# Scale and shift of three layer norms by tokens for token tile 1, with its transposes inside the next chunk's products

## The chip, the cores and the metric

The kernel runs on one core of a Trainium2 chip, as one program that is written engine by engine with its semaphores by hand. The metric is the device time of one execution in microseconds (us), the median of three runs. The profile is of one further execution.

## What is computed

Two blocks of two layers each, one after the other, on 256 tokens of width 1024 in fp32. The first block is of the RMS-norm kind (grouped, dilated and latent attention, squared-relu MLPs). The second is the one that matters here: after each mixer and after each gated feed-forward stage it normalises the sum.

```python
ALPHA = (2.0 * DEPTH) ** 0.25          # DEPTH = 2
def layer_norm(x, g, b):
    mu = x.mean(-1, keepdims=True)
    var = jnp.square(x - mu).mean(-1, keepdims=True)
    return (x - mu) * lax.rsqrt(var + 1e-5) * g + b

def second_block(x, ...):
    for layer in range(2):
        y = even_mixer(x, ...) if layer % 2 == 0 else odd_mixer(x, ...)
        x = layer_norm(ALPHA * x + y, ln1_g[layer], ln1_b[layer])
        f = conv_ffn(x, ...)   # up, causal conv over 3 tokens, silu(gate) * val, down
        x = layer_norm(ALPHA * x + f, ln2_g[layer], ln2_b[layer])
    return x
```

## The kernel before

**Weights.** All weight matrices lie in one stream of 185 chunks of 128x2048 (1 MB). SyncE loads chunk c into one of three `raw` buffers, ScalarE rounds it to `w_hi` (the function `cut`, line 1139), GpSimd forms the rest `w_lo = raw - w_hi` in four parts (line 2436), TensorE uses it up; `w_hi` and `w_lo` have four slots. ScalarE's cuts run three chunks ahead of the products (`AHEAD`). Each matmul in fp32 accuracy is three passes, hi x hi, lo x hi and hi x lo (`three`, lines 288 to 290); in `dense_beside` the activations' hi and lo parts lie side by side, so that a pair of matmuls of 512 and 256 columns (lines 336 and 338) does it.

**Activations.** `xs` holds the input of the next stage with features on the partitions: eight tiles of 128 features x 256 tokens, hi (`xs_hi`) and lo (`xs_lo`). They are handled as four pairs of feature tiles, n = 0 to 3. The last product of a mixer or feed-forward stage comes out with tokens on the partitions instead, in two token tiles t = 0 and 1 and two feature halves.

**A layer norm** (`norm(i)`, i = 5 to 8; 5, 6 and 7 are followed by a further stage, 8 is the last) begins with tokens on the partitions. VectorE adds the residual and takes the statistics (`piece`, lines 1728 to 1741). ScalarE takes the root (1224), VectorE the reciprocal and the offset (1746, 1747). Then (x - mean) / deviation is written to `h`, by ScalarE (1237) and for half of tile 1 by VectorE (1787). TensorE transposes `h` into four PSUM banks, the "turn" banks, two feature tiles and both token tiles in each (`turned`, 409). There the features are on the partitions, and gain and shift, a column of 128 values each, are applied to whole banks: by VectorE for pairs 0 and 1 (1798), by ScalarE for pairs 2 and 3 (`affine`, 1247). ScalarE rounds each bank to `xs_hi` (`high`, 1256), VectorE forms `xs_lo` (`rest`, 1658). The order of pairs is `PAIRS = (0, 2, 1, 3)` on all engines, and `TILES` is the matching order of feature tiles in the first chunk of the next stage. After the last pair ScalarE rounds one weight chunk.

The order of TensorE at such a place is: last products of tile 1, eight transposes of tile 0, eight transposes of tile 1, then the next stage's first chunk, which waits for the pairs one by one. The next stage is `fup0` after norm 5, the one-tile chunk `dt` after norm 6, and `fup1` after norm 7.

`h` is also the residual of the next norm and so needs gain and shift too. That is done later, by tokens: the rows of gain and shift are broadcast to all partitions by a DMA into `arena` (`load_rows`, line 1293), and `rows_applied(i, t)` multiplies and adds them for both token tiles (lines 1815 and 1816), between chunks 5 and 7 of the gated stage, or between the convolution chunks of the odd mixer. In `gated` a chunk of the `up` product passes `fold` on VectorE (1823), a tap on ScalarE (1303), four taps on VectorE (1877), and gating. Norm 8 already uses the broadcast rows by tokens.

Of the kernel before, what the change touches and what calls it, by code (L numbers as in the profile page):

```python
# [17 lines left out]
ACT = mybir.ActivationFunctionType  # L18
ALU = mybir.AluOpType
# [17 lines left out]
PAIRS = (0, 2, 1, 3)  # L37
TILES = (0, 1, 4, 5, 2, 3, 6, 7)
# [34 lines left out]
def build(nc, x, stream, params, consts, onehot, logc, relb, evb_row, ln_rows, pool_w, pool_mat, vec_row, vec_scratch, out):  # L73
    with ExitStack() as ctx:
# [87 lines left out]
        ln_g, ln_b = (arena[:, 13824 + 1024 * n:14848 + 1024 * n].rearrange("p (k f) -> p k f", f=P) for n in range(2))  # L162
# [114 lines left out]
        def _(pe):  # L277
# [14 lines left out]
            def dense(name, rows, first=0, tiles=2, wait=None, pairs=False, tiles_in=tuple(range(8)), between=lambda i: None,  # L292
                      after=lambda i: None, src=(xs_hi, xs_lo)):
# [6 lines left out]
                for i in range(first, rows):  # L300
# [23 lines left out]
            def dense_beside(name, rows, first=0, wait=None, tiles_in=tuple(range(8))):  # L324

                for i in range(first, rows):
# [5 lines left out]
                    for j, k in order:  # L332
                        if stepwise and j == 0 and k % 2 == 0:
# [59 lines left out]

            def turned(i):

                for t in range(TT):
                    for n in PAIRS:
                        if t == 0:
                            claim(pe, ("turn", i, n))
                        if n == 3:  # L400
                            evacuated(pe, last_piece(i, 1, t))
                        elif t == 1 and n == 2:
                            pe.wait_ge(S("normed_dve"), i - 4)
                        else:
                            pe.wait_ge(S("normed_act"), 5 * (i - 5) + (PAIRS.index(n) + 1 if t == 0 else n + 4))
                        o = bank[made[("turn", i, n)][0]]
                        for j in range(2):
                            k = 2 * n + j
                            last = nc.tensor.transpose(o[:, j * T + t * P:j * T + (t + 1) * P], h[:, k, t * P:(t + 1) * P], eye)
                        if t == 1:  # L410
                            filled(last, ("turn", i, n))
# [605 lines left out]
            dense_beside("fup0", 22, wait="n5", tiles_in=TILES)  # L1017
# [4 lines left out]
            dense("dt", 1, wait="n6", tiles=1, pairs=True, tiles_in=TILES)  # L1022
# [1682 lines left out]
```

## Time and profile before

| | |
|---|---|
| median of three runs | 1254.53 us (1253.94 to 1255.34) |
| the profiled execution's own time | 1252.82 us |
| its span, from the first to the last instruction | 1251.0 us |
| TensorE busy | 1201.8 us, 96% |
| GpSimd busy | 949.1 us, 76% |
| ScalarE busy | 674.3 us, 54% |
| VectorE busy | 603.2 us, 48% |
| mean granted TensorE clock | 0.979 of 2.4 GHz |

The time is that of the device; the span leaves out what lies before the first and after the last instruction, 1.8 us. PE is TensorE's matmuls, PEld its weight loads, DVE VectorE, ACT ScalarE, POOL GpSimd, and SPq and ACTq the queues of DMA issues. In a timeline a row is one instruction, or a few alike (xN) merged, and the brackets hold the idle time of that engine ahead of it and who ended it. Starts count from the span's start.

### The profile page before, as it was taken

The numbers are of one execution on the slowest core, as the hardware profiler recorded it, in microseconds if no ns is written. First come the engines' busy times: TensorE is split into PE (matmuls) and PEld (weight loads), VectorE is DVE, ScalarE is ACT, GpSimd is POOL, SyncE is SP. The second block draws the span as 40 slices with busy tenths as digits, with TensorE's granted clock in tenths as the row PEclk, the third lists the DMA queues.
The fourth block names the chain that finished last, engine by engine and source line by source line (L and its number), as shares of the span: only waits on it lengthen the run. The fifth ranks groups of instructions, "written<-read, shape, count | busy, mean of one in ns | idle before, by whom it ended". The sixth has DMA issues, their size and how long they took to land.

```text
span 1251.0 us, 20181 instructions
## 1 busy us (share of the span) xinstructions
PE 1201.8 (96%) x7776; PEld 1072.4 (86%) x7776; DVE 603.2 (48%) x1080; ACT 674.3 (54%) x918; POOL 949.1 (76%) x746
## 2 busy tenths in 40 slices
PE   6999999999889999999999998999998998999997
PEld 6989988999768988999978777888887976888885
DVE  4754344001773354001633746877405655777712
ACT  5755555434675555443545256566546655656641
POOL 6855889897816879898676345899896973989984
PEclk9999999999999999999989798999998998999999
DMA  8843445555412445455453214555563441645551
GB/s 302 247 142 135 169 143 197 185 185 200 154 50 102 170 163 200 175 185 188 176 202 108 93 70 150 185 205 202 171 211 134 171 156 68 235 161 211 202 187 49
DMA packets 33132, 207.51 MB, mean 166 GB/s; under 512 B 3432, under 2 KB 7656, under 8 KB 8728
## 3 DMA queue, kind: packets, MB, share of 16 engines
q1 hardware_dynamic: 29728, 198.17, 44.7%
q10 hardware_dynamic: 3320, 8.14, 2.0%
q8 instruction: 62, 1.02, 0.3%
q14 instruction: 22, 0.18, 0.0%
HBM read 205.24 MB, written 1.59 MB: 165 GB/s over the span
## 4 chain that ended last, share of the span: by engine, by line
POOL 53%; issue 22%; PE 22%; DVE 2%; ACT 1%; POOLq 0%; DVEq 0%; ACTq 0%
POOL w_lo L2436 53%; PE bank L336 7%; PE bank L288 4%; PE bank L289 3%; PE bank L290 3%; PE bank L338 3%; ACT w_hi L1139 0%; DVE bank L1798 0%; ACT arena L1586 0%; POOLq L2433 0%; DVE stats L1739 0%; PE bank L1046 0%; DVE xs L2379 0%; PE bank L1081 0%; PE bank L1096 0%
## 5 line engine op out<-in xcount | busy, mean ns | idle before, releaser
L2436 POOL TENSOR_TENSOR w_lo<-raw,w_hi 128x512 fp32r<-128x512 f32 x740 | 946.4, 1317 | 284.8 <-ACT w_hi L1139 284.6
L1139 ACT ACTIVATE w_hi<-raw 128x2048 fp32r<-128x2048 f32 x185 | 351.7, 1910 | 168.8 <-PE bank L290 110.4
L336 PE MATMUL bank<-xs,w_hi 128*128 128x512 f32 x1024 | 366.4, 402 | 3.5 <-DVE xs L1658 3.5
L338 PE MATMUL bank<-xs,w_lo 128*128 128x256 f32 x1024 | 289.5, 283 | 0.0
L336 PEld LDWEIGHTS bank<-xs,w_hi 128*128 128x128 f32 x1024 | 194.6, 190 | 52.8 <-issue 4.1
L288 PE MATMUL bank<-hT_hi,w_hi 128*128 128x256 f32 x680 | 194.7, 286 | 2.3 <-issue 1.9
L338 PEld LDWEIGHTS bank<-xs,w_lo 128*128 128x128 f32 x1024 | 195.7, 191 | 0.0
L290 PE MATMUL bank<-hT_hi,w_lo 128*128 128x256 f32 x680 | 192.4, 283 | 0.0
L288 PE MATMUL bank<-xs,w_hi 128*128 128x256 f32 x576 | 169.3, 294 | 3.6 <-DVE xs L1658 2.0
L289 PE MATMUL bank<-xs,w_hi 128*128 128x256 f32 x576 | 166.4, 289 | 0.0
L290 PE MATMUL bank<-xs,w_lo 128*128 128x256 f32 x576 | 166.1, 288 | 0.0
L289 PE MATMUL bank<-hT_lo,w_hi 128*128 128x256 f32 x512 | 145.0, 283 | 0.0
L288 PEld LDWEIGHTS bank<-hT_hi,w_hi 128*128 128x128 f32 x680 | 128.6, 189 | 5.5 <-issue 5.4
L290 PEld LDWEIGHTS bank<-hT_hi,w_lo 128*128 128x128 f32 x680 | 128.6, 189 | 0.0
L288 PEld LDWEIGHTS bank<-xs,w_hi 128*128 128x128 f32 x576 | 113.9, 198 | 8.7 <-issue 7.8
L289 PEld LDWEIGHTS bank<-xs,w_hi 128*128 128x128 f32 x576 | 114.1, 198 | 0.1
L1823 DVE TENSOR_REDUCE tb<-bank 128x256 f32<-128x512 f32 x128 | 82.2, 683 | 66.4 <-PE bank L338 66.3
L290 PEld LDWEIGHTS bank<-xs,w_lo 128*128 128x128 f32 x576 | 113.9, 198 | 0.0
L1877 DVE SCALAR_TENSOR_TENSOR bank<-tb,par,bank 128x254 f32<-128x254 f32 (+1 forms) x176 | 85.8, 488 | 40.4 <-ACT bank L1303 35.8
L289 PEld LDWEIGHTS bank<-hT_lo,w_hi 128*128 128x128 f32 x512 | 96.6, 189 | 0.0
L288 PE MATMUL bank<-w_hi,hT_hi 128*128 128x512 f32 x212 | 84.0, 396 | 0.4 <-POOL w_lo L2436 0.2
L289 PE MATMUL bank<-w_lo,hT_hi 128*128 128x512 f32 x212 | 82.9, 391 | 0.0
(330 smaller groups left out, 1576.0 us busy)
## 6 DMA issues: line engine op xcount, KB each, us to landing
raw<-stream SPq DMA_DIRECT2D x185, 1024.0 KB, 4.8
arena<-ln_rows ACTq DMA_DIRECT2D x4, 1024.0 KB, 5.8
arena<-vec_scratch ACTq DMA_DIRECT2D x8, 256.0 KB, 6.5
con<-consts SPq DMA_DIRECT2D x1, 1288.0 KB
h<-x SPq DMA_DIRECT2D x2, 512.0 KB, 7.4
out<-h SPq DMA_DIRECT2D x4, 256.0 KB, 2.3
con<-pool_mat ACTq DMA_DIRECT2D x1, 768.0 KB, 9.6
vec_scratch<-vec_row ACTq DMA_DIRECT2D x1, 512.0 KB
```

The costliest lines, as they stand in the source:

```text
L288: mm(out, lh, rh, start=start, stop=False, skip_group_check=True)
L289: mm(out, lh, rl, start=False, stop=False, skip_group_check=True)
L290: return mm(out, ll, rh, start=False, stop=stop, skip_group_check=True)
L336: mm(o[j][:, :], hi[:, k, s], xs[:, k, :, :].rearrange("p a t -> p (a t)"), start=(k == tiles_in[0]), stop=False, skip_group_check=True)
L338: last = mm(o[j][:, 0:T], lo[:, k, s], xs_hi[:, k, :], start=False, stop=(k == tiles_in[-1]), skip_group_check=True)
L1139: af(w_hi[:, c % CUT].rearrange("p a b -> p (a b)"), raw[:, c % RAW, :], ACT.Copy)\
L1823: ins = v.tensor_reduce(tb[:, i % 2, j * T:(j + 1) * T], o[:, :].rearrange("p (a t) -> p t a", a=2), AX.X, ALU.add)
L1877: ins = v.scalar_tensor_tensor(t[:, j, tap:T], u[:, j, 0:T - tap], pc("fcw", 132 * layer + 44 * (2 - tap) + ti), t[:, j, tap:T], ALU.mult, ...
L2436: ins = nc.gpsimd.tensor_tensor(w_lo[:, slot_c].rearrange("p a b -> p (a b)")[:, part], raw[:, slot_r, part], w_hi[:, slot_c].rearrange("p ...
```

## The change

For norms 5, 6 and 7 gain and shift of token tile 1 are applied before its transposes, with tokens on the partitions, by VectorE alone: `gained_pair` computes (z - mean) x gain, `finished_pair` multiplies by the inverse deviation and adds the shift. The offset column of tile 1 is no longer computed, and ScalarE no longer normalises any of tile 1. Tile 0 is normalised and transposed as before, but its gain and shift are applied by ScalarE to its half of each turn bank alone (128x128), right after its own transposes. The transposes of tile 1 leave `turned`: those of pairs 0 and 1 stand ahead of the first products of the next chunk, those of pair 2 ahead of the products of pair 1, and those of pair 3 ahead of the products of pair 2. The order of pairs is 0 to 3. ScalarE's weight chunk is rounded after the roundings of pairs 0 and 1. `rows_applied` now treats tile 0 alone and is called once for each norm. The rows have to be there earlier: those of norm 5 are loaded into a second place (`EARLY`) during the even mixer and once more into the old place in chunk 1 of the gated stage, those of norm 7 during the odd mixer, those of norms 6 and 8 as before at chunk 9. No shape, type or amount of product changes.

```diff
             def dense_beside(name, rows, first=0, wait=None, tiles_in=..., turn=None):
                     for j, k in order:
+                        if stepwise and turn and j == 0 and k % 2 == 0:
+                            turns_ahead(turn, k // 2)
                         if stepwise and j == 0 and k % 2 == 0:
                             pe.wait_ge(S("xs_ready"), XS[wait] - 3 + tiles_in.index(k) // 2)
...
             def turned(i):
-                for t in range(TT):
-                    for n in PAIRS:
...
+                for n in range(4):
+                    claim(pe, ("turn", i, n))
+                    if n == 3:
+                        evacuated(pe, last_piece(i, 1, 0))
+                    else:
+                        pe.wait_ge(S("normed_act"), 3 * (i - 5) + n + 1)
+                    transposed(i, n, 0).then_inc(S("first_turned"), 1)
+            def second_turned(i, n):
+                pe.wait_ge(S("affine_act"), 4 * (i - 5) + n + 1)
+                if n == 3:
+                    evacuated(pe, last_piece(i, 1, 1))
+                else:
+                    pe.wait_ge(S("finished_dve"), 3 * (i - 5) + n + 1)
+                filled(transposed(i, n, 1), ("turn", i, n))
+            def turns_ahead(i, n):
+                for ahead in (0, 1) if n == 0 else (n + 1,):
+                    if ahead < 4:
+                        second_turned(i, ahead)
...
 # ScalarE, norm(i)
+                def affine(n):
+                    act.wait_ge(S("first_turned"), 4 * (i - 5) + n + 1)
+                    o = bank[made[("turn", i, n)][0]]
+                    for j in range(2):
+                        k = 2 * n + j
+                        ins = af(o[:, j * T:j * T + P], o[:, j * T:j * T + P], ACT.Identity, bias=pc(b, p0 + k), scale=pc(g, p0 + k))
+                    ins.then_inc(S("affine_act"), 1)
...
 # tile 0 is normalised, four pairs, as before
+                    affine(0)
+                    affine(1)
 # after the root of tile 1
+                affine(2)
+                affine(3)
+                for n in range(4):
                     o = full(act, ("turn", i, n))
                     af(xs_hi[:, 2 * n:2 * n + 2, :], o[:, :].rearrange("p (a b) -> p a b", a=2), ACT.Copy).then_inc(S("xs_hi"), 1)
-                cut(START[{5: "fup0", 6: "dt", 7: "fup1"}[i]] - 1 + AHEAD)
+                    if n == 1:
+                        cut(START[{5: "fup0", 6: "dt", 7: "fup1"}[i]] - 1 + AHEAD)
...
 # VectorE, norm(i), tile 1
+                def gained_pair(n):
+                    link(v.scalar_tensor_tensor(second(n), second(n), moments[1][:, 0:1], ln_gain(at)[:, 2 * n:2 * n + 2, :],
+                                                ALU.subtract, ALU.mult))
+                def finished_pair(n):
+                    ins = v.scalar_tensor_tensor(token_pair(n, 1), second(n), inverse[:, 1:2], ln_shift(at)[:, 2 * n:2 * n + 2, :],
+                                                 ALU.mult, ALU.add)
...
+                gained_pair(0)
+                invert(1)
+                finished_pair(0)
+                gained_pair(1)
+                finished_pair(1)
+                low(0)
+                gained_pair(2)
+                finished_pair(2)
+                low(1)
+                gained_pair(3)
+                finished_pair(3)
+                low(2)
+                low(3)
...
-            def rows_applied(i, t):
+            def rows_applied(i):
...
-                hh = h[:, :, t * P:(t + 1) * P]
+                hh = h[:, :, 0:P]
...
-                    if i in (5, 7):
-                        rows_applied(5 + 2 * layer, i // 7)
+                    if i == 5:
+                        rows_applied(5 + 2 * layer)
...
-                if i in (1, 2):
-                    rows_applied(6, i - 1)
+                if i == 1:
+                    rows_applied(6)
...
 # ScalarE: loads of the rows
-                    if i in (1, 9):
-                        n = 2 * layer + i // 9
-                        if n:
-                            act.wait_ge(S("ln_applied"), 2 * n)
-                        load_rows(n)
+                    if i == 1 and layer == 0:
+                        load_rows(0, "ln_rows5_late")
+                    if i == 9:
+                        act.wait_ge(S("ln_applied"), 1 + 2 * layer)
+                        load_rows(1 + 2 * layer, f"ln_rows{6 + 2 * layer}")
...
                 if p == 3:
+                    load_rows(0, "ln_rows5", EARLY)
...
             chunks("od_pool", 2)
+            act.wait_ge(S("ln_applied"), 2)
+            load_rows(2, "ln_rows7")
```

`second(n)` is pair n of tile 1: in `h` for n = 0 and 1, in its PSUM bank for n = 2 and 3.

## Rows read from the trace of the kernel before

**Rows 1.** The page: busy time, and the shares of the chain by engine.
```profile
PE 1201.8 (96%) x7776; PEld 1072.4 (86%) x7776; DVE 603.2 (48%) x1080; ACT 674.3 (54%) x918; POOL 949.1 (76%) x746
POOL 53%; issue 22%; PE 22%; DVE 2%; ACT 1%; POOLq 0%; DVEq 0%; ACTq 0%
```

**Rows 2.** Waits, 700 to 1251 us: total, times, longest.
```profile
PE bank L409 <- ACT h L1237: 6.7, 3, 2.3
...
PE bank L336 <- DVE xs L1658: 3.5, 2, 2.0
...
PE bank L288 <- DVE xs L1658: 2.0, 1, 2.0
...
PEld bank L288 <- POOL w_lo L2436: 1.1, 2, 0.6
```

**Rows 3.** Timeline of PE: transposes of tile 1, first products of each norm.
```profile
756.91 1.58 PE L409 MATMUL bank<-con,h 128*128 128x128 f32 x8 [2.19 <-ACT h L1237]
760.03 0.76 PE L336 MATMUL bank<-xs,w_hi 128*128 128x512 f32 x1 [1.54 <-DVE xs L1658]
...
953.21 0.55 PE L288 MATMUL bank<-xs,w_hi 128*128 128x256 f32 x1 [1.97 <-DVE xs L1658]
...
1055.58 0.77 PE L336 MATMUL bank<-xs,w_hi 128*128 128x512 f32 x1 [1.97 <-DVE xs L1658]
```

**Rows 4.** Timelines of DVE and ACT in norm 5.
```profile
755.24 0.21 DVE L1741 BATCH_NORM_AGGREGATE stats<-stats 128x2 f32<-128x12 f32 x1
755.81 0.16 DVE L1746 RECIPROCAL stats<-stats 128x1 f32<-128x1 f32 x1 [0.36 <-ACT stats L1224]
...
757.39 1.91 DVE L1798 TENSOR_SCALAR bank<-bank,par 128x256 f32<-128x256 f32 x4 [0.26 <-PE bank L409]
759.20 2.14 DVE L1658 TENSOR_TENSOR xs<-bank,xs 128x512 fp32r<-128x512 f32 x3
...
753.62 0.55 ACT L1237 ACTIVATE h<-bank,stats 128x256 f32<-128x256 f32 x1
...
758.52 1.57 ACT L1256 ACTIVATE xs<-bank 128x512 fp32r<-128x512 f32 x3
...
761.49 3.71 ACT L1139 ACTIVATE w_hi<-raw 128x2048 fp32r<-128x2048 f32 x2
```

**Rows 5.** Windows: length, busy of PE, PEld, DVE, ACT, POOL (instructions), granted clock, DMA.
```profile
757.00:760.00 3.00, 1.50 (x8) 1.02 (x8) 2.69 (x7) 2.74 (x7) 0.00 (x0) 0.58 0.02 5
...
951.50:953.20 1.70, 0.00 (x0) 0.02 (x1) 1.66 (x5) 1.70 (x5) 0.00 (x0) 0.65 0.00 0
...
1053.70:1055.60 1.90, 0.03 (x1) 0.06 (x1) 1.86 (x5) 1.90 (x5) 0.00 (x0) 0.69 0.00 0
1055.60:1060.80 5.20, 5.20 (x16) 4.43 (x17) 1.94 (x3) 5.10 (x6) 1.78 (x2) 0.50 0.00 0
...
764.00:790.00 26.00, 26.00 (x148) 22.57 (x148) 15.29 (x31) 16.80 (x21) 25.43 (x21) 0.99 0.58 205
```

**Rows 6.** Groups by form, 700 to 1251 us: busy, mean ns of one.
```profile
L1247 ACT ACTIVATE bank<-bank,par 128x256 f32<-128x256 f32 x12 | 6.0, 551 | 0.8 <-PE bank L409 0.8
...
L1586 ACT ACTIVATE arena<-tb,small 128x256 f32<-128x256 f32 x8 | 4.0, 502 | 4.3 <-DVEq L2360 4.2
...
L1586 ACT ACTIVATE arena<-tb,small 128x128 f32<-128x128 f32 x8 | 3.1, 387 | 0.0
...
L2375 DVE SCALAR_TENSOR_TENSOR bank<-arena,par,bank 128x256 f32<-128x256 f32 x4 | 1.9, 483 | 0.1
```

**Rows 7.** GpSimd's timeline, and line 1816: ns minimum, median, maximum.
```profile
763.48 20.05 POOL L2436 TENSOR_TENSOR w_lo<-raw,w_hi 128x512 fp32r<-128x512 f32 x16 [13.58 <-ACT w_hi L1139]
...
794.79 7.00 POOL L2436 TENSOR_TENSOR w_lo<-raw,w_hi 128x512 fp32r<-128x512 f32 x4 [0.60 <-ACT w_hi L1139]
...
L1816 DVE TENSOR_TENSOR h<-h,arena x6: 1224/2200/2204, 797.2 to 1107.9; 128x1024 f32<-128x1024 f32 x6
```

**Rows 8.** The page's DMA issues: KB each, median us to landing.
```profile
arena<-ln_rows ACTq DMA_DIRECT2D x4, 1024.0 KB, 5.8
```

More of the change, by code:

```diff
@@ L161, in build, with ln_gain, ln_shift @@
         lgO = tb
-        ln_g, ln_b = (arena[:, 13824 + 1024 * n:14848 + 1024 * n].rearrange("p (k f) -> p k f", f=P) for n in range(2))
+        LATE, EARLY = 13824, 2048
+        def ln_gain(at=LATE):
+            return arena[:, at:at + 1024].rearrange("p (k f) -> p k f", f=P)
+        def ln_shift(at=LATE):
+            return arena[:, at + 1024:at + 2048].rearrange("p (k f) -> p k f", f=P)
         pooled = sq[:, 4:8, :]
@@ L292, in dense @@
             def dense(name, rows, first=0, tiles=2, wait=None, pairs=False, tiles_in=tuple(range(8)), between=lambda i: None,
-                      after=lambda i: None, src=(xs_hi, xs_lo)):
+                      after=lambda i: None, src=(xs_hi, xs_lo), turn=None):
                 for i in range(first, rows):
@@ L322, in dense, with dense_beside @@
                     after(i)
-            def dense_beside(name, rows, first=0, wait=None, tiles_in=tuple(range(8))):
+            def dense_beside(name, rows, first=0, wait=None, tiles_in=tuple(range(8)), turn=None):
                 for i in range(first, rows):
@@ L332, in dense_beside @@
                     for j, k in order:
+                        if stepwise and turn and j == 0 and k % 2 == 0:
+                            turns_ahead(turn, k // 2)
                         if stepwise and j == 0 and k % 2 == 0:
@@ L392, in last_half, with transposed @@
                 turned(i)
-            def turned(i):
-                for t in range(TT):
-                    for n in PAIRS:
[L398 to L411, printed above, removed]
+            def transposed(i, n, t):
+                o = bank[made[("turn", i, n)][0]]
+                for j in range(2):
+                    k = 2 * n + j
+                    last = nc.tensor.transpose(o[:, j * T + t * P:j * T + (t + 1) * P], h[:, k, t * P:(t + 1) * P], eye)
+                return last
+            def turned(i):
+                for n in range(4):
[16 more added lines that the diff above has]
+                        second_turned(i, ahead)
             def down_by_tokens(name, kt, ready, i):
@@ L1745, in invert @@
                     dve.wait_ge(S("deviated"), 2 * (i - 5) + t + 1)
+                    if i < 8 and t == 1:
+                        v.reciprocal(inverse[:, 1:2], deviation[:, 1:2]).then_inc(S("inverted"), 1)
+                        dve.wait_ge(S("inverted"), 2 * (i - 5) + 2)
+                        return
                     link(v.reciprocal(inverse[:, t:t + 1], deviation[:, t:t + 1]))
```

102 lines of the change are left out of this document (40 added, 62 removed).

## The prediction

> **What bounds the kernel now.** I read the page first, then the waits of the second block (700 to 1251 us), then the three places where a layer norm interrupts the products, engine by engine, and last the granted clock there. TensorE is busy 96% of the span; the chain that ended last spends 53% on GpSimd's low parts of the weights [rows 1]. The two don't contradict: a chain goes through whatever released each step, and what matters is whether TensorE stood still for it. It did not: after 700 us its waits for `w_lo` come to 1.1 us on its weight loads, while 12.2 us lie at the norms: 6.7 for the first transposes of token tile 1, 3.5 and 2.0 for the first `xs_lo` [rows 2]. So TensorE is the bound, and a norm counts by how long it keeps products away. I call the three changed ones norms 5, 6 and 7.
>
> At each there is a second loss. In norm 5 the variance of tile 1 is there at 755.24 + 0.21 = 755.45, the first product starts at 760.03, 4.58 later [rows 3, 4]. And the granted clock falls to 1.2 GHz: the means 0.58, 0.65 and 0.69 of three stretches put the fall at 757.5, 952.0 and 1054.4 (for the first: x + 0.5 (3 - x) = 3 x 0.58, x = 0.48) [rows 5]. A pair of products (512 columns, then 256) then takes 5.2/8 = 0.65 us, against 26/74 = 0.351 at 2.4 GHz (148 instructions in 26 us) [rows 5]. In norm 7 the half clock lasts from 1054.4 to 1060.8, 6.4 us, 5.2 of them with products in them; in norm 5 from 757.5 to 764.0, 4.0 with products.
>
> **The change, part by part.** Times count from the variance of tile 1; a handover between VectorE and ScalarE costs 0.04, one to TensorE 0.1 to 0.14 (759.20 + 0.69 to 760.03).
>
> 1. *The chain to the first product.* Before: root, reciprocal, offset, normalising, eight transposes, scale and shift of whole banks, rounding, remainder: 4.58. After, on VectorE: (x - mean) x gain for pair 0, reciprocal, x inverse + shift, the same two for pair 1, then the remainder of pair 0. No row has this form; the nearest, a scalar_tensor_tensor of 128x256 with a column and an SBUF operand, takes 0.483 [rows 6]. Below, its bound is 0.4; above, 0.55, the price of the scale-and-shift form (L1798: 1.91 for four overlapping, so 0.46 at least). I take 0.48, the same operation. So 0.52 + 0.20 (the reciprocal is 0.16; the root runs beside the first multiplication) + 0.52 = 1.24 for pair 0 and 2.28 for pair 1. The transposes of pair 0 follow at 1.33, and their reader 0.48 after that (756.91 to 757.39) at 1.8 [rows 3, 4].
>  On ScalarE: eight scale-and-shifts of 128x128 in place of four of 128x256. The Exp on 128x128 takes 0.115 less than on 128x256 (0.387, 0.502), so 0.551 - 0.115 = 0.44 each, 0.33 apart [rows 6]; bounds 0.39 and 0.55. Four lie ahead of the root but start when ScalarE has normalised tile 0, about 754.1 (753.62 and its 0.55), 1.3 before the variance: hidden at 0.33 apart, 0.5 late at the upper bound [rows 4]. Four follow the root: 0.33 + 1.4 = 1.7. The rounding of pair 0 is then 1.8 to 2.4 (0.60), the remainder 2.45 to 3.14, the first product 3.3: **1.3 us sooner** than 4.58. At the upper bounds of all three it is 0.3 sooner.
> 2. *The weave.* Eight transposes no longer stand ahead of all products: those of pairs 2 and 3 (0.25 each, from 1.15 to 1.58 for eight) are inside the first chunk. Behind each hang a rounding (0.60) and a remainder (0.69), so the pair's products can't start until 0.48 + 0.60 + 0.04 + 0.69 + 0.14 = 1.95 after the transposes start, and the weave gives them only one pair of products as cover: 4 x 0.351 = 1.4 at full clock, 2.6 at half. At full clock the first chunk runs 3.3 to 9.8 in norms 5 and 7 (waits of 0.35, 0.35 and 0.2 between the pairs); at half clock it has no wait but goes twice as slowly. Before it ended at 4.58 + 4.0 + 9.8 x 0.351 = 12.0 in norm 5 and 4.58 + 5.25 + 8 x 0.351 = 12.6 in norm 7.
>  Norm 6 is followed by `dt`, 24 products of 256 columns: 6 for each pair, 0.7 us at full clock. There the cover is gone, the pairs wait for VectorE, and it ends at 8.7, against 4.58 + 24 x 0.65/3 = 9.8 at half clock.
> 3. *What is left where the clock falls as before.* The slow time is then nearly the same and products do more of their work in it. If the rise stays at its moment, I get 0.1, 0.1 and 0.4 for the three; if it moves with the products, 0.55, 0.45 and 0.65. I take the middle: 0.3 + 0.25 + 0.5 = **1.05**.
> 4. *Where the clock doesn't fall.* Against the slow chunk before, 12.0 - 9.8 = 2.2 in norm 5, 9.8 - 8.7 = 1.1 in norm 6, 12.6 - 9.8 = 2.8 in norm 7. Products resume at 760.03, 953.21 and 1055.58 less 1.3, so at 758.7, 951.9 and 1054.3 [rows 3]; the falls were at 757.5, 952.0 and 1054.4 [rows 5]. In norm 5 it falls first. In 6 and 7 products resume within 0.1 of it: even odds each. One spared of the two is worth 0.85 or 2.3 more, 1.6 on the mean.
> 5. *The rounding of a weight chunk between the pairs.* Two ran at 761.49, six us after the variance; one now starts at 3.4 and holds ScalarE until 5.3. It delays the rounding of pair 2 only at full clock, by 0.15, and that is in the 9.8. GpSimd had stood idle 13.58 us there and starts 2.7 sooner [rows 4, 7]. As TensorE hardly waits for `w_lo`, that is worth nothing up to the 1.1 of [rows 2]; I take 0.
> 6. *Rows applied to tile 0 alone.* Three times two tensor_tensor of 128x1024 leave VectorE, 1.2 to 2.2 us each [rows 7]. They are beside products that don't wait: 0. Without that cover one such pair would be worth 4.4.
> 7. *Loads.* Five of 1 MB instead of four, 5.8 us to landing [rows 8]. The new one is issued before the last weight chunks of the mixer's output are rounded, so more than two chunks ahead of its reader. The one for norm 7 moves to the stage after norm 6, past SyncE's weight chunks. ScalarE waits there for `rows_applied(6)`; behind that wait are the copies of the pooling input, and TensorE's pooling products behind them. But ScalarE has by then rounded and gated all four convolution chunks, whose taps VectorE does after `rows_applied(6)`, so the wait finds it done. Issue and wait: 0; if either were late, the first chunk of the stage pays at most 5.8.
>
> The sum: 1.05 + 1.6 = 2.65 off. The profiled execution had 1252.82 and a span of 1251.0; it should come to 1250.2 and 1248.4. The median of the three runs is 1.7 above the profiled one, so **1251.9**.
>
> **The rivals.** *a. The clock falls at all three.* Gain 1.05: 1253.5. For it: in norm 5 it must, and a late operation of 0.1 us decides the others. *b. Both or all three are spared*, gain 1.05 + 0.85 + 2.3 = 4.2, with norm 5 (2.2 - 0.3 more) 6.1: 1250.3 or 1248.4. For it: products resume 1.3 us sooner, which need not meet the fall at the same moment in each execution. *c. The weave eats what the start gives*: the small scale-and-shifts cost as much as whole ones and each remainder comes late, gain 0 to 0.5: 1254.3. For it: the dependence of 1.95 us stands behind only one pair of products. *d. Slower: VectorE and GpSimd get into each other's way.* `rows_applied` has both inputs in SBUF; its second operation took 1.22 us once and 2.20 as a rule, and GpSimd's four parts took 7.00 beside it instead of 20.05/4 = 5.01 [rows 7]. The new operations of pairs 0 and 1 also have both inputs in SBUF, four of them ahead of the first product. If each loses 2.20 - 1.22 = 1.0 us as that one did, the start is 4.0 - 1.3 = 2.7 late at each of three norms: 8.1, so 1262.6. It decides from 0.48 + 1.3/4 = 0.8 us an operation. Against it: GpSimd is idle for 13.58 us ahead of 763.48 [rows 7], and the weight rounding that wakes it comes after these four.
>
> The Trainium skill (SBUF, Who interferes with whom) says that a VectorE instruction with two SBUF inputs and a GpSimd instruction that reads SBUF exclude each other, the later one blocked until the other ends. By that rule each of the four could wait up to one GpSimd part of 20.05/16 = 1.25 us, 5.0 in all, were GpSimd working; the trace agrees in the 7.00 us, but with GpSimd idle the rule gives nothing, and it is what rival d would rest on.
>
> **How the numbers follow.** One of two spared 0.36; a 0.27; b 0.20; c 0.09; d 0.08. A change of 0.2%, 2.5 us, is about what a measurement of this kernel can tell from none. Faster by more: nearly all of b, some 0.6 of the first (norm 7 spared gives 3.4, norm 6 alone 1.9), hardly any of a: 0.43. Slower: d and a trace of c, 0.09. The rest 0.48. The range leaves out d, half of c and the far end of b: 1249.6 to 1254.6. The likeliest case alone spans 1251.0 to 1253.0.
>
> **What the profile would show.** Step 1: first product 3.3 us after the variance of tile 1 (4.58 before); if over 4.3, the prices of the small operations are wrong, and the rows of L1247's and L1787's successors say which. Step 2: waits of TensorE inside the first chunk under 0.5 us each where the clock is full. Steps 3 and 4: granted clock between the norm and the second chunk; it is the number on which most of the gain hangs, and two falls more or fewer make the prediction wrong by up to 2.3 us each. Step 5: GpSimd resumes near 5.3 after the variance. Step 6: two operations of 128x1024 in the place of four each time, no change in TensorE's waits. Step 7: no wait for rows, no new wait on raw chunks.

## The result, and the profile after

The changed kernel takes 1247.22 us, the median of 7 runs (1243.4 to 1249.87), against 1253.62 for the kernel before in 7 runs (1251.94 to 1255.34). The ratio is 0.9956 with a 95% interval of 0.994 to 0.9972: 5.5 us faster (3.5 to 7.5); the two medians alone lie 6.4 apart. I had forecast 2.65 us, 1251.9, and a range down to 1249.6; the time lies below it. The profiled execution after took 1243.4 us with a span of 1241.6, 3.8 us under its own median, so one pair of profiles overstates the change (9.4 us).

The page after, against [rows 1]: busy times, the chain's shares by engine.

```profile
PE 1195.7 (96%) x7776; PEld 1068.7 (86%) x7776; DVE 594.1 (48%) x1077; ACT 675.2 (54%) x924; POOL 943.2 (76%) x746
...
PE 43%; POOL 36%; issue 16%; DVE 3%; ACT 2%; DMA 0%; POOLq 0%; DVEq 0%; SPq 0%; ACTq 0%
```

TensorE is the bound as before, with the same 7776 matmuls in 6.1 us less busy time: none is gone, so they took less time on the mean.

**The three norms were built as forecast.** TensorE's timeline in norm 5 (start, duration, shape, idle time before and its releaser), VectorE's, ScalarE's and GpSimd's, against [rows 3, 4, 7]:

```profile
752.46 1.22 PE L409 MATMUL bank<-con,h 128*128 128x128 f32 x8
755.87 0.41 PE L409 MATMUL bank<-con,h 128*128 128x128 f32 x2 [2.19 <-DVE h L1825]
756.79 0.66 PE L409 MATMUL bank<-con,h 128*128 128x128 f32 x2 [0.51 <-DVE h L1825]
757.69 0.80 PE L346 MATMUL bank<-xs,w_hi 128*128 128x512 f32 x1 [0.24 <-DVE xs L1682]
...
754.20 0.21 DVE L1765 BATCH_NORM_AGGREGATE stats<-stats 128x2 f32<-128x12 f32 x1
754.52 0.48 DVE L1820 SCALAR_TENSOR_TENSOR h<-h,stats,arena 128x256 f32<-128x256 f32 x1
...
755.24 0.48 DVE L1825 SCALAR_TENSOR_TENSOR h<-h,stats,arena 128x256 f32<-128x256 f32 x1
...
753.03 1.47 ACT L1253 ACTIVATE bank<-bank,par 128x128 f32<-128x128 f32 x4
...
757.98 1.90 ACT L1163 ACTIVATE w_hi<-raw 128x2048 fp32r<-128x2048 f32 x1
...
759.96 5.04 POOL L2484 TENSOR_TENSOR w_lo<-raw,w_hi 128x512 fp32r<-128x512 f32 x4 [11.11 <-ACT w_hi L1163]
```

The variance of tile 1 is there at 754.20 + 0.21 = 754.41; the first product starts 3.28 us later (forecast 3.3, before 4.58). From tile 0's transposes to the first product it is 5.23, 5.15 and 5.28 us in the three norms, against 6.53, 6.46 and 6.59. The new operations of VectorE take 0.48 each, ScalarE's small ones 1.47 for four.

**The clock was not.** Windows of norms 5, 6 and 7 after (length, busy time of PE, PEld, DVE, ACT, POOL with instructions, granted clock, DMA), against [rows 5]:

```profile
757.70:759.90 2.20, 2.20 (x7) 1.91 (x8) 2.09 (x5) 2.18 (x2) 0.00 (x0) 0.50 0.00 0
760.40:764.00 3.60, 3.60 (x22) 2.98 (x21) 1.38 (x2) 1.40 (x3) 3.60 (x4) 1.00 0.00 0
...
944.90:947.60 2.70, 1.68 (x10) 1.16 (x10) 2.28 (x5) 2.17 (x4) 0.00 (x0) 1.00 0.00 0
947.90:951.10 3.20, 3.20 (x14) 2.95 (x15) 2.00 (x4) 1.88 (x4) 2.34 (x2) 0.50 0.02 5
...
1046.80:1049.70 2.90, 2.90 (x10) 2.52 (x11) 2.51 (x5) 1.92 (x2) 0.90 (x1) 0.51 0.01 3
1049.80:1054.00 4.20, 4.19 (x24) 3.44 (x23) 1.38 (x2) 1.87 (x3) 4.02 (x4) 0.95 0.00 0
```

It fell to 1.2 GHz at every norm, at norm 6 1.1 us after products had resumed (946.74), so no norm was spared. But each stretch at 1.2 GHz was 3.41 us long, where before it was 6.83 at all three.

**Where the time went.** I cut each trace at the start of tile 0's transposes of norms 5, 6 and 7 and where the first chunk behind each ends and the next starts (behind `dt` in norm 6). "Norm" is from the transposes to that point, "ffn" from there to the next norm (the other chunks of `fup0` or `fup1`, then the down products) and in the last column to the end of the program. What lies ahead of norm 5 holds nothing of the change but one load of rows and takes between 749.8 and 755.8 in all profiles. With three more profiles of the kernel before and one more of the changed one (experiments 1 and 2), in us:

```text
                 norm 5    ffn 0  norm 6  odd mixer  norm 7    ffn 1   sum
before            14.17   179.08   11.72      90.52   14.86   187.15  497.5
before, 2nd       14.31   178.73   10.66      88.79   14.83   186.74  494.1
before, 3rd       14.27   179.11   11.71      90.67   14.84   187.17  497.8
before, 4th       14.37   178.70   10.70      88.79   14.86   186.73  494.2
after             12.76   176.37   11.10      88.81   13.31   186.79  489.1
after, 2nd        14.20   178.63   11.11      88.82   13.02   186.78  492.6
mean difference   -0.80    -1.41   -0.09      -0.87   -1.68    -0.17   -5.0
```

The mean difference of 5.0 lies well inside the measured 3.5 to 7.5, but these are means of four and of two profiles. The norms give 0.80 + 0.09 + 1.68 = 2.6 us, the 2.65 I had forecast. The rest, 2.45 us, lies in stages in which I had costed the change at nothing. The two ffn stages, 1.58 of it, end before the change in [rows 2]'s wait of the weight loads for `w_lo`; after it, TensorE has no wait for `w_lo` left from 700 us on. A good part of this 1.58 is one stage, the 176.37: there a chunk of `fup0` took 5.55 us, in "after, 2nd" 5.65. Experiment 5 takes that up.

### The profile page after: what moved, and what is told of

Same layout as the page of the kernel before. It is cut to its first block, busy times and chain, and to the rows that moved or that the text cites. A ratio compares the mean times of both kernels' runs of the same rounds, so it can differ in the third digit from the quotient of the medians.

```text
span 1241.6 us, 20201 instructions
## 1 busy us (share of the span) xinstructions
PE 1195.7 (96%) x7776; PEld 1068.7 (86%) x7776; DVE 594.1 (48%) x1077; ACT 675.2 (54%) x924; POOL 943.2 (76%) x746
## 4 chain that ended last, share of the span: by engine, by line
PE 43%; POOL 36%; issue 16%; DVE 3%; ACT 2%; DMA 0%; POOLq 0%; DVEq 0%; SPq 0%; ACTq 0%
POOL w_lo L2484 36%; PE bank L346 13%; PE bank L348 7%; PE bank L294 6%; PE bank L295 6%; PE bank L296 6%; ACT w_hi L1163 1%; PE bank L686 1%; DMA raw<-stream 0%; PE bank L409 0%; PE bank L950 0%; PE bank L680 0%; ACT arena L1608 0%; PE bank L708 0%; DVE stats L1763 0%
## 5 line engine op out<-in xcount | busy, mean ns | idle before, releaser
L1871 DVE TENSOR_REDUCE tb<-bank 128x256 f32<-128x512 f32 x128 | 82.2, 684 | 60.5 <-PE bank L348 60.4
```

The costliest lines, as they stand in the source:

```text
L1871: ins = v.tensor_reduce(tb[:, i % 2, j * T:(j + 1) * T], o[:, :].rearrange("p (a t) -> p t a", a=2), AX.X, ALU.add)
```

## The experiments

Ratios are to the kernel before in runs on the same chip. Theory 1 of the expectations puts the gain in the half-clock stretches and the pace of the stages behind; the others are named in each.

**1. The changed kernel again.** No edit.

> The changed kernel once more, for further times and a second profile. Theory 1 (the clock at the norms): the first product comes 3.3 us after the variance of tile 1, 1.3 sooner than before, and this halves the stretch at 1.2 GHz at each norm, from 6.5 to about 3.2 us; both together give 3.6 us at the three norms (1.4, 0.65 and 1.55 to the end of the first chunk). The rest of the difference between the two profiles (2.2 us from 5.55 instead of 5.65 us a chunk in fup0, 1 us ahead of norm 5, 2 us in the odd mixer) is then the execution's and should not repeat: a chunk of fup0 takes 5.65 here, time near 1248.5. Theory 2 (VectorE's and GpSimd's work taken off the chunks behind the norms makes the products faster): a chunk of fup0 takes 5.55 again, and the time is 1245 to 1247.

Measured: 1248.34 us, 0.9957 (0.9942 to 0.9973), the same gain, and the chunks of `fup0` took 5.65 us again, as theory 1 had it. The stretch at norm 5 was 6.83 us this time, at 6 and 7 it was 3.41, so the halving is not certain at every norm. This is the row "after, 2nd".

**2. The kernel before, three times more** (one run and profile each), to see what it does unchanged.

> The kernel before, for a second profile. If the half clock at the start of the odd mixer's last product (1040.8 to 1044.2, 1.7 us lost) belongs to the kernel, it is here again; if it belongs to the execution, it may be absent, and 90.5 us from the end of dt to norm 7 become 88.8, as in four executions of the changed kernel and its variants. At the norms: 14.0 to 15.5 us from the first transposes of norms 5 and 7 to the end of the next chunk, 11.7 in norm 6.

> A third profile of the kernel before. Theory A (the execution's pace): where a gated stage starts at 5.55 us a chunk it falls back to 5.65 at chunk 9 to 11, where tile 1's rows are applied, with two chunks of 5.7 or more; a stage at 5.65 shows no long chunk. From the first chunk's end to norm 6 it takes 179.1 us at 5.65. Theory B (only TensorE's direct waits count): the same 0.5 us more than without tile 1's rows, whatever the pace.

> A fourth profile of the kernel before, with the same expectations; the half clock in the odd mixer (1.7 us) in about half of such profiles.

Measured: 1246.55, 1254.86 and 1246.24 us. Two of them have what I took for fruits of the change: a stretch of 3.41 us at norm 6 and no half clock at the end of the odd mixer (0.0 instead of 3.41 us around 1040). Norms 5 and 7 stayed at 6.83 in all four. These single executions lie up to 8 us apart, so one profile of before is no baseline to 1 us; the table takes means. The 2nd and the 4th begin all their ffn stages with chunks of 5.55 us, and yet these are only 0.4 us shorter than those of the 3rd with 5.65. Behind tile 1's rows the chunks were back at 5.65 in two of the four, as theory A had it, and not in the other two.

**3. TensorE kept busy in the norms, in both kernels.** Products nobody reads, into the bank that the next chunk overwrites, fill the wait. Before: 8 behind each tile's transposes; after: 8 behind tile 0's, 2 behind pair 0's and 2 behind pair 1's.

```diff
+            def keep_busy(i, n, first=True):
...
+                for _ in range(n):
+                    mm(bank[idle[i]][:, :], hi[:, 0, 0:P], hi[:, 0:2, :].rearrange("p a b -> p (a b)"), start=True, stop=True,
+                       skip_group_check=True)
...
+                keep_busy(i, 8)
```

> The changed kernel with eight unused products between the transposes of tile 0 and the first ones of tile 1, two between the transposes of pairs 0 and 1, and two ahead of the first product. Theory 1: no half clock at the norms at all; from the first product the first chunk of fup0 and fup1 takes 6.5 us instead of 7.5 and 8.0, dt ends 0.8 sooner, so 3 us less than the changed kernel: 1244 to 1245.5, and 2 to 3 us less than the kernel before with the same products, as the start of 1.3 us at each norm is then all that is left of the change, and in part eaten by the waits between the pairs. Theory 2: as the changed kernel, within 1 us.

> The kernel before with eight products of 512 columns (results unused, overwritten) between the transposes of tile 0 and those of tile 1 and eight more ahead of the first product, at norms 5, 6 and 7, so that TensorE works on while it waits. Theory 1: the granted clock stays at 2.4 GHz at the norms; the first chunks no longer hold 6.5 us at half clock, worth 2 us in norm 5, 2.6 in norm 6 and 2.6 in norm 7, less 0.2 us where the products hold back the next step: 1246 to 1248. Theory 2 (the clock is not what the change bought): no more than 1.5 us off, 1252 to 1254. A rival within theory 1: the unused products delay the transposes, and eat some of it.

The changed kernel with it took 1242.95 us (1239.88 to 1244.9), 0.9923 (0.9907 to 0.9938). It beats both kernels, and is lower than theory 1 gave it (1244 to 1245.5). Its TensorE in norm 5, timeline and windows:

```profile
750.80 2.10 PE L423 MATMUL bank<-w_hi 128*128 128x512 f32 x8
753.22 0.41 PE L409 MATMUL bank<-con,h 128*128 128x128 f32 x2 [0.32 <-DVE h L1844]
...
755.05 0.50 PE L346 MATMUL bank<-xs,w_hi 128*128 128x512 f32 x1
...
753.20:756.00 2.80, 2.71 (x13) 1.79 (x14) 2.38 (x6) 2.27 (x4) 0.00 (x0) 1.00 0.00 0
756.00:761.00 5.00, 5.00 (x30) 4.20 (x29) 2.92 (x6) 3.09 (x4) 3.93 (x4) 1.00 0.00 0
```

The first product is as early as without the filling (755.05 - 749.82 = 5.23), the clock stays at 2.4 GHz, and the norms take 11.70, 10.58 and 11.76 us, 3.1 and 4.3 less together than in the table's two profiles after. By the medians of the result and of experiment 1 the filling is worth 4.3 to 5.4 us.

The kernel before with it took 1253.62 us, 1.0005 (0.9994 to 1.0016), and nothing was gained, though the norms fell to 12.25, 9.62 and 12.31, 6.6 us less than in [rows 5]'s profile. The ffn stages took 182.53 and 190.60, some 3.4 longer each. Its waits from 700 us on (total, times, longest), and VectorE's, ScalarE's and GpSimd's timelines in the first ffn stage:

```profile
PEld bank L336 <- POOL w_lo L2455: 6.3, 4, 1.7
PE bank L336 <- POOL w_lo L2455: 5.0, 4, 1.4
...
794.67 6.65 DVE L1834 TENSOR_TENSOR h<-h,arena 128x1024 f32<-128x1024 f32 x1
801.36 1.23 DVE L1835 TENSOR_TENSOR h<-h,arena 128x1024 f32<-128x1024 f32 x1
...
803.08 0.38 ACT L1336 ACTIVATE hT_hi<-bank 128x256 fp32r<-128x256 f32 x1 [7.90 <-DVE bank L1881]
...
788.97 11.27 POOL L2455 TENSOR_TENSOR w_lo<-raw,w_hi 128x512 fp32r<-128x512 f32 x9
807.25 5.05 POOL L2455 TENSOR_TENSOR w_lo<-raw,w_hi 128x512 fp32r<-128x512 f32 x4 [7.01 <-ACT w_hi L1158]
812.50 6.98 POOL L2455 TENSOR_TENSOR w_lo<-raw,w_hi 128x512 fp32r<-128x512 f32 x4 [0.20 <-ACT w_hi L1158]
```

The chain: the first operation of `rows_applied`, on tile 0, takes 6.65 us, until 1.1 us behind the end of GpSimd's unbroken run (788.97 + 11.27 = 800.24), and the second until 802.59; ScalarE waits 7.90 for the gate product behind it on VectorE; its next weight rounding is late, so GpSimd idles 7.01. Then tile 1's rows come and slow GpSimd's parts again (6.98 from 812.50), and behind these TensorE waits for `w_lo`, first at 819.5. The norms are shorter, GpSimd starts as late as before, so less slack is left; experiment 4 shows which of the two applications is one too many.

**4. The same, with rows applied to tile 0 alone** (tile 1's residual lacks gain and shift).

```diff
-                    if i in (5, 7):
-                        rows_applied(5 + 2 * layer, i // 7)
+                    if i == 5:
+                        rows_applied(5 + 2 * layer, 0)
```

> The kernel before, with the unused products at the norms, and with gain and shift left out for tile 1's residual (rows applied to tile 0 alone; the output differs from the reference's). If tile 1's rows are what made TensorE wait in the middle of the gated stages, the waits are gone, the stages take 178.8 and 187 us after the first chunk instead of 182.5 and 190.6, and the 6 us won by the full clock come through: 1246 to 1247.5. If the waits came from something else (the weights, GpSimd), the time stays at 1253.

Measured: 1246.06 us, 0.9943 (0.9928 to 0.9957): the rows of tile 1 cost 7.6 us there, as I had expected. Both long operations on tile 0's rows are left, one in each ffn stage, and GpSimd idles 7.00 behind each as before. But TensorE's matmuls wait for `w_lo` 0.5 us in all from 700 us on, instead of 6.2:

```profile
793.23 6.62 DVE L1834 TENSOR_TENSOR h<-h,arena 128x1024 f32<-128x1024 f32 x1
...
1084.72 6.69 DVE L1834 TENSOR_TENSOR h<-h,arena 128x1024 f32<-128x1024 f32 x1
...
PEld bank L336 <- POOL w_lo L2455: 0.9, 1, 0.9
```

The two ffn stages took 178.7 and 186.8 us, 3.8 less each than with tile 1's rows, which is the whole 7.6. So what costs most is not the long operation but a second application behind it, before GpSimd has made up for the first.

**5. Step 6 alone, in the kernel before** (the edit of experiment 4 and the same for the mixer, without the filling), and two more profiles of it.

> The kernel before with gain and shift left out for tile 1's residual (rows applied to tile 0 alone; the output differs from the reference's), without unused products. Putting tile 1's rows back cost the changed kernel about 1.8 us, and the second profile of the kernel before shows chunks of 5.73 and 5.75 us where those rows are applied. Theory 1: VectorE's load there is a cover almost used up already: 0 to 1.5 us faster. Rival (my step 6): 0.

> A second profile with rows applied to tile 0 alone. Theory A: a gated stage that starts at 5.55 us a chunk keeps that pace to its end (184.5 us from the end of the first chunk of fup1 to the end, 176.4 to norm 6 in fup0), one at 5.65 takes 186.8 and 178.6. Theory B: 186.8 and 178.6 whatever the pace at first.

> A third profile of that kernel, with the same expectations. If the half clock in the odd mixer is absent again in both, as in its first profile, it goes with tile 1's rows there; if it is present in one, it does not.

Measured: 1247.94 us, 0.9977 (0.9958 to 0.9995), so 2.9 us faster (0.6 to 5.3). Step 6's zero is outside the interval; theory 1's upper end of 1.5 is inside it, though the estimate lies above. The medians alone differ by 5.8, as eight of the twelve runs lie at 1246.55 to 1248.69 and four at 1251.21 to 1254.22. Where the gain comes from is seen in GpSimd's timeline: first the 4th profile of before, then the changed kernel, in the first ffn stage.

```profile
791.31 7.03 POOL L2436 TENSOR_TENSOR w_lo<-raw,w_hi 128x512 fp32r<-128x512 f32 x4 [0.32 <-ACT w_hi L1139]
800.59 5.08 POOL L2436 TENSOR_TENSOR w_lo<-raw,w_hi 128x512 fp32r<-128x512 f32 x4 [2.25 <-ACT w_hi L1139]
805.85 7.02 POOL L2436 TENSOR_TENSOR w_lo<-raw,w_hi 128x512 fp32r<-128x512 f32 x4 [0.17 <-ACT w_hi L1139]
815.12 5.06 POOL L2436 TENSOR_TENSOR w_lo<-raw,w_hi 128x512 fp32r<-128x512 f32 x4 [2.25 <-ACT w_hi L1139]
820.38 5.05 POOL L2436 TENSOR_TENSOR w_lo<-raw,w_hi 128x512 fp32r<-128x512 f32 x4 [0.19 <-ACT w_hi L1139]
...
899.64 42.52 POOL L2436 TENSOR_TENSOR w_lo<-raw,w_hi 128x512 fp32r<-128x512 f32 x34
...
932.31 0.47 PE L288 MATMUL bank<-w_hi,hT_hi 128*128 128x512 f32 x1 [1.81 <-POOL w_lo L2436]
```

```profile
791.91 7.02 POOL L2484 TENSOR_TENSOR w_lo<-raw,w_hi 128x512 fp32r<-128x512 f32 x4 [0.32 <-ACT w_hi L1163]
801.20 5.07 POOL L2484 TENSOR_TENSOR w_lo<-raw,w_hi 128x512 fp32r<-128x512 f32 x4 [2.27 <-ACT w_hi L1163]
806.45 5.08 POOL L2484 TENSOR_TENSOR w_lo<-raw,w_hi 128x512 fp32r<-128x512 f32 x4 [0.18 <-ACT w_hi L1163]
...
869.57 5.08 POOL L2484 TENSOR_TENSOR w_lo<-raw,w_hi 128x512 fp32r<-128x512 f32 x4 [0.23 <-ACT w_hi L1163]
875.11 5.07 POOL L2484 TENSOR_TENSOR w_lo<-raw,w_hi 128x512 fp32r<-128x512 f32 x4 [0.47 <-ACT w_hi L1163]
```

GpSimd needs 5.26 us a chunk (820.38 - 815.12, its idle 0.19 being the handover). Each `rows_applied` costs it 7.02 - 5.06 in its parts and 2.25 - 0.19 behind them, 4.0 us. TensorE takes a chunk in 5.55 or 5.65 us, so GpSimd wins back 0.3 or 0.4 a chunk. In the changed kernel it has done so by 875.11, where its idle time grows: it is ahead. With a second application it never is, and 140 us after the cause TensorE waits at the end of the down products, 1.8 us.

The `fup` chunks of a stage start at one of the two paces (13 of the 34 stages in the 17 profiles at 5.55), and no profile shows it change but behind a chunk in which TensorE waited for `w_lo`. In the down products, where no profile differs but at the end, from the last `fup` product to the next norm it is 60.2 us in the first and 60.0 in the second in every profile without tile 1's rows that has no other wait for `w_lo`. With them it is 60.7 and 60.4 where the stage ran at 5.65, and 62.3 (before, 4th) and 62.0 (before, 2nd) where it ran at 5.55, with 0.25 more in the two chunks of the application itself. Where the pace fell from 5.55 to 5.65 at that place, the end is 61.1 and 60.8. So the rows cost 0.4 to 0.5 of a slow stage, and of a quick one all that it is quicker by: no first ffn stage with them was shorter than 178.7 us, and the quick ones without them are 176.33 to 176.37, at 5.55 to their end, as theory A had it. My estimate from these: two stages, each with 13 chances in 34 of 2.3 us and 21 of 0.45, make 2.3 us, about what this experiment and the next measure. At the end of both stages the profile of this experiment has no wait for `w_lo`, and experiment 6's has them back.

The half clock at the end of the odd mixer was there in both later profiles, as in these windows of the first of them:

```profile
1037.00:1039.00 2.00, 2.00 (x18) 1.92 (x17) 0.00 (x0) 1.28 (x1) 2.00 (x3) 0.99 0.07 25
1039.00:1041.00 2.00, 2.00 (x7) 1.71 (x7) 1.12 (x3) 0.35 (x2) 1.73 (x2) 0.50 0.00 0
```

TensorE is busy throughout. So that half clock doesn't hang on tile 1's rows.

**6. The changed kernel with `rows_applied` for both tiles again** (tile 1 gets gain and shift twice).

```diff
-                    if i == 5:
-                        rows_applied(5 + 2 * layer)
+                    if i in (5, 7):
+                        rows_applied(5 + 2 * layer, i // 7)
```

> The changed kernel with gain and shift multiplied and added for tile 1 as well, a second time on that tile, at the places they had before (so the residual of tile 1 is no longer the reference's). By the prediction's step 6 this lies under the products: no change. Since the kernel before, once its products ran at full clock, lost 3.45 us in each gated stage (chunks of 7.3 and 6.9 us instead of 5.65 about where tile 1's rows are applied), I now expect the cover to be partly gone here too: where the first chunk of the stage is short, TensorE waits for VectorE and ScalarE, 0 to 2 us in each of the two gated stages, 1.5 us slower than the changed kernel in all. Rival: 0.

Measured: 1249.57 us, 0.9972 (0.9962 to 0.9982), 1.2 to 2.4 above the two medians of the changed kernel, where I had expected 1.5. Its first ffn stage took 179.13 us in its profile. The waits at the end of the down products, first and second stage:

```profile
PE bank L294 <- POOL w_lo L2484: 0.3, 1, 0.3
...
PE bank L294 <- POOL w_lo L2484: 0.5, 1, 0.5
```

**7. The weight rounding between the pairs: taken out of the change, and put alone into the kernel before.**

```diff
 # changed kernel, ScalarE, norm(i)
-                    if n == 1:
+                    if n == 3:
                         cut(START[{5: "fup0", 6: "dt", 7: "fup1"}[i]] - 1 + AHEAD)
```

> The changed kernel with the weight chunk rounded after all four roundings of the norm, as before. By the prediction's step 5 the place is worth nothing, or as much as 0.15 us at each norm, for it no longer holds up the rounding of pair 2 where the clock is full: the time is that of the changed kernel within 0.5 us. Rival: the earlier wake of GpSimd is part of the gain, 0.5 us or more at each stage (the stretch between norms 5 and 6 took 178.63 us after the first chunk, 179.08 before): 1.5 us slower than the changed kernel.

> The kernel before with one part of the change alone: the weight chunk is rounded between the second and the third of the four roundings of the norm. GpSimd is woken some 2 us sooner, but TensorE's products there don't come sooner, and the rounding of pairs 1 and 3 and their remainders come 1.9 us later. Theory 1 (the parts only work together: the early rounding pays for the products that the weave brings forward): no gain, -0.5 to +1 us against the kernel before. Rival (the gain of the change is the weight supply): 2 us or more faster.

Alone it gains nothing: 1253.53 us, 1.0012 (0.9995 to 1.0029). The rest without it gains nothing either: 1253.51 us, 1.0007 (0.9991 to 1.0023), 5.2 to 6.3 us slower than the whole change by the medians, where I had expected 1.5 at most. Its ScalarE and GpSimd from norm 5 on, VectorE's operation on the rows, and its waits:

```profile
763.34 0.60 ACT L1284 ACTIVATE xs<-bank 128x512 fp32r<-128x512 f32 x1 [3.06 <-PE bank L409]
766.34 3.71 ACT L1163 ACTIVATE w_hi<-raw 128x2048 fp32r<-128x2048 f32 x2
...
768.32 35.08 POOL L2484 TENSOR_TENSOR w_lo<-raw,w_hi 128x512 fp32r<-128x512 f32 x28 [17.27 <-ACT w_hi L1163]
810.41 5.02 POOL L2484 TENSOR_TENSOR w_lo<-raw,w_hi 128x512 fp32r<-128x512 f32 x4 [7.00 <-ACT w_hi L1163]
...
797.27 7.21 DVE L1863 TENSOR_TENSOR h<-h,arena 128x1024 f32<-128x1024 f32 x1
...
PE bank L346 <- POOL w_lo L2484: 2.8, 2, 1.5
PE bank L294 <- POOL w_lo L2484: 2.4, 2, 1.2
```

The weave spreads ScalarE's roundings of the pairs over the first chunk. Weights rounded behind them start at 766.34, and GpSimd has idled 17.27 us instead of 13.58 before and 11.11 in the changed kernel. GpSimd then works 35.08 us without a pause and has not caught up when tile 0's rows are applied: that operation takes 7.21 us (8.65 in the second ffn stage), GpSimd idles 7.00 behind it, and TensorE waits 5.2 us for low parts in all. The chunk there takes 7.17 in the first ffn stage and 7.28 in the second, and the end of each stage comes 1.5 later.

This is the chain of experiment 3 again. In the ffn stages of the 17 profiles the first operation on the rows took 6.62 to 8.65 us in the six cases in which GpSimd had worked without a pause since the norm, and 2.28 to 2.31 in all others, where it had caught up. So a late first weight chunk and the rows hang together: the first decides what the second costs.

**8. Both in the kernel before: rounding between the pairs, rows for tile 0 alone.**

> Both of these in the kernel before (output as in the run with rows applied to tile 0 alone). What is then missing of the change is the start of the products, 1.3 us sooner with the transposes woven in and the shorter half clock. Theory 1: that start is at least half of the gain of 5.5 us: this version is 0 to 2.5 us faster than the kernel before. Rival (the work off VectorE and the weights in time are the gain): 4 to 5.5 us faster.

Measured: 1248.49 us, 0.997 (0.9955 to 0.9984), 3.8 faster (2.0 to 5.6), between the two expectations. Its norms took 14.40, 11.42 and 14.57 us, no less than before. So some two thirds of the gain (3.8 of 5.5) come without the new norm, but the intervals are wide, and by the table the norms give 2.6 of 5.0. How the gain divides is known to about 1 us at best.

**9. The first product late again.** Three idle operations of VectorE ahead of the first remainder in the changed kernel.

```diff
+                for _ in range(3):
+                    link(v.scalar_tensor_tensor(tb[:, :, 0:P], tb[:, :, 0:P], moments[1][:, 0:1], tb[:, :, P:2 * P], ALU.mult, ALU.mult))
                 low(0)
```

> The changed kernel with three more operations of 128x256 on VectorE (on an unused buffer) ahead of the first remainder, which puts off the first product by some 1.3 us, to where it was before. Theory 1: the stretch at half clock is about 6.5 us long again at norms 5 and 7, and with the start of 1.3 us lost three times the kernel loses all it won, or more, as the weave stays: 1252 to 1255. Theory 2: only the later starts are lost, at most 3 x 1.3 less what the waits between the pairs cover, so 1.5 to 3.5 us: 1249 to 1251.

Measured: 1251.2 us, 0.9988 (0.9974 to 1.0002), between the two theories and nearer to theory 2. The first products came 6.39, 6.33 and 6.44 us after the transposes, 1.15 later than in the changed kernel, and it cost 2.9 to 4.0 us by the medians. The stretch was 6.83 again at norms 5 and 6, and 3.41 at 7. Norm 5, timeline and window, and a window of norm 7, whose first product came at 1055.12:

```profile
759.99 0.79 PE L346 MATMUL bank<-xs,w_hi 128*128 128x512 f32 x1 [1.49 <-DVE xs L1682]
...
760.00:764.50 4.50, 4.50 (x15) 3.92 (x16) 3.01 (x6) 1.53 (x2) 3.48 (x3) 0.50 0.00 0
...
1052.00:1054.90 2.90, 0.82 (x4) 0.40 (x4) 2.76 (x6) 2.37 (x5) 0.00 (x0) 1.00 0.00 0
```

At norm 7 the clock fell only at 1054.98, 0.14 ahead of the first product. That fits all the others. In the 14 profiles without filling there are 42 falls at norms 5 to 7. In the 13 stretches of 3.41 us the first product came between 1.11 ahead of the fall and 1.00 behind it; in the 29 of 6.83 us it came 1.00 to 2.85 behind it. The fall itself lies anywhere from 3.6 to 6.3 us behind tile 0's transposes, so an earlier first product makes the short stretch likelier, not certain.

## Why the prediction missed, step by step

- **Step 1 held.** First product 3.28 us after the variance, forecast 3.3. VectorE's new operation took 0.48 (bounds 0.4 and 0.55) and ScalarE's small one 0.43 on the mean (bounds 0.39 and 0.55).
- **Step 2 held at norms 5 and 7.** The matmuls of the first chunk wait for no remainder there once they have begun, only a weight load does, 0.29 and 0.32. At full clock (experiment 3) that chunk took 6.47 us, forecast 6.5. At norm 6 the matmuls waited 0.29, and 0.54 in the second profile, just over the 0.5 that I had given as the limit.
- **Steps 3 and 4: their sum stood, their mechanism did not.** I had 1.05 where the clock falls with "the slow time nearly the same" and 1.6 for a norm that is spared if products resume before the fall. No norm was spared, not even norm 6, where they had resumed 1.1 us before it. And the slow time was not the same: 6.83 us before (I had read 6.4 and 6.5), and 3.41 after at norm 7 in both profiles and at norm 5 in one. Norm 7 gained 1.68, norm 5 0.80, norm 6 0.09, as the kernel before already has the short stretch there in two of four profiles. That the sum of 2.6 meets 2.65 is luck of two opposite errors. What goes with the length is how long behind the fall the first product comes (experiment 9): at norm 7 1.01 to 1.79 us in the kernel before and its variants, all long, and 1.00 at most in the changed one and its variants, all short. (Experiment 9 is left out of these.) At norm 5 it is 0.99 to 1.67 in the changed kernel and its variants, one short of four. The price of the half clock was right: with none left, experiment 3's norms are 6.3 us shorter than the mean before, where rival b with norm 5 had 6.1.
- **Step 5 held only for the kernel before.** The early rounding is worth nothing alone (experiment 7), and 5.2 to 6.3 us inside this change. GpSimd's 13.58 us of idle time did not matter, but 17.27 did. The forecast priced neither the harm that the weave does to the weight supply nor the cure; in the whole change they cancel, and that too is luck.
- **Step 6 is the one that failed**: rows applied to tile 0 alone, "beside products that don't wait: 0". It is worth 2.9 us (0.6 to 5.3) alone, 1.2 to 2.4 taken back out of the changed kernel, and 7.6 in the filled kernel before. With 2 to 3 us for it, the 2.65 of the other steps becomes some 5, and the measured 5.5 is met. Products did wait, but not beside it: two applications put GpSimd 8 us back, and TensorE pays at the end of the down products, up to 140 us later. Both rows were there: GpSimd's four parts at 7.00 for 5.01 [rows 7], and the weight loads' 1.1 us for `w_lo` [rows 2], which I had set against step 5. What no row of one profile of before could show is that this late GpSimd also takes the 2.2 us of a stage at the quicker pace, as that profile has none. The ffn stages give 1.58 of the 5.0 us in the table.
- **Step 7 held.** No wait for rows or raw chunks was found behind the moved loads; the page has five loads of 1024 KB.
- **Rival d did not happen.** Each of the four operations ahead of the first product took 0.48; GpSimd was idle (11.11 us to 759.96), so the collision it priced could not come. It did come elsewhere, at the rows (experiments 3 and 7).

Open: the 0.87 us of the odd mixer. Its half clock was in none of the six profiles of the changed kernel and its variants, and in seven of the eleven of the kernel before and its variants; experiment 5 shows it with rows for tile 0 alone. It is not in those profiles of before whose stretch at norm 6 was the short one, but which leads to which wasn't separated. Open too is what sets a stage at 5.55 or 5.65.

## What to carry to other kernels

"Beside products that don't wait" proves a zero only if no feeder of the bound is slowed either: price an operation by what it takes from the engine that feeds the bound, and follow that engine's lead to the end of the stage, where the debt falls due. Test the parts of a change both alone and missing: the weight rounding between the pairs gave nothing alone, and the rest gave nothing without it. And a few products into a bank that is overwritten anyway took another 4.3 to 5.4 us off the changed kernel, about as much as all the rearranging, but nothing off the kernel before, whose GpSimd could not keep up.

## What the runs showed of the hardware

- One VectorE operation on two SBUF operands of 128x1024 (the product or the sum of `rows_applied`) took 1.23 us with GpSimd idle, and up to 2.31 in the ffn stages where GpSimd had caught up, across the end of one of its parts. It took 6.62 to 8.65 where GpSimd had worked without a pause since the norm. The Trainium skill (SBUF — State Buffer, Who interferes with whom) has it that a VectorE instruction with two SBUF inputs and a GpSimd instruction that reads SBUF shut each other out, the later one waiting for the earlier. The trace agrees that they do, but the 6.65 of experiment 3 is longer than the one part of 1.25 that such a wait would cover: some four parts of GpSimd ran while VectorE's operation stood. In the odd mixer the same operation took 1.2 to 2.5 beside unbroken runs of GpSimd too, so what decides who gets in is not shown.
- The time at 1.2 GHz came in steps: 0, 3.41 or 6.83 us at norms 5 to 7 of 17 profiles. It was 3.41 where the first product came at most 1.00 us behind the fall, 6.83 where it came 1.00 to 2.85 behind it, and with TensorE filled so that its matmuls idled 0.47 us at most at a time the clock did not fall.
- TensorE's granted clock also fell at the end of the odd mixer (0.50 from 1039 to 1041 in experiment 5), with TensorE busy 2.00 of 2.00 us before and in it.
- The same pair of a 512- and a 256-column product ran at 0.347 or 0.353 us at full clock (5.55 or 5.65 us for 16), through a whole stage or until TensorE had waited for weights: the pace then fell in four stages and rose in two.
